# Rotary rotation of q and k cut into single steps on VectorE, the copies of the angles placed earlier, and a convolved pair at the end of the first stage

## The diff under test

The order of the pairs: the two last ones change places, so that the q pair is pair 15 and the "c" pair of C tiles (features 22 and 23) is pair 16.

The rotation: `finish` keeps the taps alone. The product with the cosines becomes `by_cosine` and the sum `rotate`, and DVE's list takes them apart: the product of a behind the combination c12 and the split of the last operand, the product of b and the sum of a behind the split of t3, the sum of b behind c22. On ACT the copy of an "r" tile b stands ahead of `keep_p1`. On SP the exchange of b is issued ahead of the next pair's weights instead of behind them.

The angles: `trig(0)` stands ahead of `hi_b21(1)`, `trig(1)` behind `taken(0)`; the two `turn`s of pair 0 on PE move behind P5 and ahead of P7.

Two pieces of the table of decays move: `table_dt_first` from group 3 to group 4 on DVE, `table_exps` from the end to group 8 on ACT.

The end: weights of z come in three places (`z_2` is new), two of the eight low parts are subtracted on POOL, and the list of the last group is written anew. PE's wait for `conv_done` ahead of z is as it was.

```diff
-         ("r", 2), ("c", 5), ("c", 6), ("c", 7), ("c", 11), ("r", 3))
+         ("r", 2), ("c", 5), ("c", 6), ("c", 7), ("r", 3), ("c", 11))
...
         @block.sync
-            for i in range(1, N_PAIRS):
-                if i < LAST:
-                    load_pair(i + 1)
-                for n in (2 * i - 2, 2 * i - 1):
-                    if not tiles[n].conv and n % 2:
-                        swap(n)
...
-                    if not tiles[n].conv and n % 2:
-                        store_q(n - 1)
-                        store_q(n)
+            for i in range(1, LAST):
+                a, b = tiles[2 * i - 2], tiles[2 * i - 1]
+                if not a.conv:
+                    swap(b.n)
+                load_pair(i + 1)
+                for t in (a, b):
...
+                    if not t.conv:
+                        store_q(t.n)
...
             load_step(0)
-            swap(2 * LAST)
-            swap(2 * LAST + 1)
-            load_step(1)
...
-            for n in (2 * LAST, 2 * LAST + 1):
-                store_q(n)
+            sp.wait_ge(carry.z_lo_done, 6)
+            load_step(1)
+            store_features(2 * LAST)
+            store_features(2 * LAST + 1)
...
         @block.gpsimd
+            for n in (2 * LAST - 2, 2 * LAST - 1):
+                by_sine(n)
+            for k in (6, 7):
+                pool.wait_ge(carry.z_hi_done, k + 1)
+                pool.wait_ge(carry.z_lo_done, 6)
+                pool.tensor_tensor(carry.z_lo[:, k], z_place(3)[:, k - 6], carry.z_hi[:, k].bitcast(F32),
+                                   ALU.subtract).then_inc(carry.z_lo_done, 1)
...
-            for n in (2 * LAST, 2 * LAST + 1):
-                by_sine(n)
...
         @block.scalar
             hi_t2(1)
+            trig(0)
             hi_b21(1)
-            act.wait_ge(cw_in, 16)
-            taken(0)
             act.wait_ge(v_stored, 16)
             act.wait_ge(s1_ready, TH)
             act.activation(s1_hi[:], s1_f[:], ACT.Copy).then_inc(sum_hi_done, 1)
+            act.wait_ge(cw_in, 16)
+            taken(0)
+            trig(1)
             hi_t4(1)
...
-                keep_p1(i)
-                taken(b.n)
-                if i == 1:
-                    trig(0)
-                    trig(1)
+                    keep_p1(i)
+                    taken(b.n)
+                else:
+                    taken(b.n)
+                    keep_p1(i)
...
+                if i == 8:
+                    table_exps()
...
+            for k in range(6):
+                high_z(k)
             taken(2 * i)
+            high_z(6)
+            high_z(7)
...
             taken(2 * i + 1)
+            silu(2 * i)
+            silu(2 * i + 1)
...
         @block.vector
-            def finish(n):
+            def finish(n, taps=range(1, TAPS)):
...
+            def by_cosine(n):
+                t = tiles[n]
                 dve.wait_ge(swapped[t.j], 16 * REP * (t.q_n + 1))
                 dve.wait_ge(trig_out, 2)
                 dve.tensor_tensor(xc[:, t.j], xc[:, t.j], cos_f[:], ALU.mult).then_inc(cos_done, 1)
+
+            def rotate(n):
+                t = tiles[n]
                 dve.wait_ge(cos_done, t.rot_n + 1)
                 dve.wait_ge(sin_done, t.rot_n + 1)
-                dve.tensor_tensor(xc[:, t.j], xc[:, t.j], rot_place(n), ALU.add).then_inc(rot_done, 1)
+                dve.tensor_tensor(xc[:, t.j], xc[:, t.j], xt[:, t.j], ALU.add).then_inc(rot_done, 1)
...
             for i in range(1, LAST):
-                finish(2 * i - 2)
+                a, b = tiles[2 * i - 2], tiles[2 * i - 1]
+                if a.conv:
+                    finish(a.n)
                 if i > 1:
                     c12(i - 1)
                 lo_b22(i)
...
-                if i == 3:
+                if i == 4:
                     table_dt_first()
                 if i == 5:
                     table_dt_rest()
+                if not a.conv:
+                    by_cosine(a.n)
                 lo_t3(i + 1)
-                finish(2 * i - 1)
+                if b.conv:
+                    finish(b.n)
+                else:
+                    by_cosine(b.n)
+                    rotate(a.n)
                 u2_of(i)
                 u3_of(i)
                 c22(i)
+                if not b.conv:
+                    rotate(b.n)
...
             c21(i)
-            for k in range(4, KT):
-                low_z(k)
+            finish(2 * i, range(1, 2))
             c12(i)
+            finish(2 * i, range(2, TAPS))
             dve.wait_ge(carry.g_hi_done, 1)
             dve.tensor_tensor(carry.g_lo[:, 0], carry.g_raw[:, 0], carry.g_hi[:, 0].bitcast(F32),
                               ALU.subtract).then_inc(carry.g_lo_done, 1)
+            finish(2 * i + 1)
...
-            finish(2 * i)
-            finish(2 * i + 1)
...
         @block.tensor
-                if before[0].turns:
-                    turn(a - 2)
                 if i == 1:
                     pe.wait_ge(sum_lo_done, 2)
+                elif before[0].turns:
+                    turn(a - 2)
...
-                if before[1].turns:
+                if i > 1 and before[1].turns:
                     turn(a - 1)
+                if i == 1:
+                    turn(0)
...
                 op(i, 7)
+                if i == 1:
+                    turn(1)
                 product(bank(b, 0), b22(i), (s4_hi, s4_lo), False).then_inc(product_done, 1)
             pe.wait_ge(conv_done, totals["c"])
             for k in range(KT):
-                pe.wait_ge(carry.z_lo_done, k + 1)
+                pe.wait_ge(carry.z_lo_done, k + 1 if k < 6 else KT)
```

More of the change, by code:

```diff
@@ L542, in _ @@
                         sp.dma_start(dst, A[src].partition_broadcast(P)).then_inc(carry.rows_in, 16)
-                if not tiles[2 * i].conv and i < LAST:
+                if not tiles[2 * i].conv:
                     swap(2 * i)
+            swap(2 * LAST - 1)
+            sp.wait_ge(product_done, OPS * (LAST - 1))
             for j in range(2):
                 sp.dma_start(carry.g_raw[:, j], A["w_gate"][j]).then_inc(carry.g_in[j], 16)
-            for q in range(2, 4):
-                load_z(q)
+            load_z(2)
+            store_q(2 * LAST - 2)
+            load_z(3)
+            store_q(2 * LAST - 1)
             for j in range(2):
                 sp.wait_ge(t_stored[j], 16 * totals["k", j])
-                sp.wait_ge(f_stored[j], 16 * totals["f", j])
-                sp.wait_ge(q_stored[j], 16 * (totals["q", j] - 1))
+                sp.wait_ge(f_stored[j], 16 * (totals["f", j] - 1))
             sp.wait_ge(v_stored, 16)
@@ L890, in _, with high_z @@
             hi_b22(i)
-            silu(2 * i - 2)
+            taken(2 * i - 1)
             keep_p1(i)
-            taken(2 * i - 1)
-            silu(2 * i - 1)
-            act.preload_act_table_set("natural_log_exp_and_others")
-            table_exps()
             act.wait_ge(product_done, OPS * (i - 1) + 3)
-            for k in range(KT):
-                q = k // 2
-                act.wait_ge(carry.z_in[q % 2], 16 * (q // 2 + 1))
-                place = carry.z_late[:, k - 4] if q >= 2 else carry.z_raw(q)[:, k % 2]
-                act.activation(carry.z_hi[:, k], place, ACT.Copy).then_inc(carry.z_hi_done, 1)
+            def high_z(k):
+                act.wait_ge(carry.z_in[k // 2 % 2], 16 * (k // 4 + 1))
+                act.activation(carry.z_hi[:, k], z_place(k // 2)[:, k % 2], ACT.Copy).then_inc(carry.z_hi_done, 1)
+            for k in range(6):
+                high_z(k)
             taken(2 * i)
+            high_z(6)
+            high_z(7)
             act.wait_ge(carry.g_in[0], 16)
@@ L1170, in _ @@
             i = LAST
[L1171 removed]
             c12(i - 1)
             lo_b22(i)
[L1174 removed]
+            by_cosine(2 * i - 2)
+            by_cosine(2 * i - 1)
+            rotate(2 * i - 2)
             u2_of(i)
```

70 lines of the change are left out of this document (30 added, 40 removed).

## What the kernel has to compute

```python
u = rms_norm(x, norm_mix_pre_w)
proj = u @ w_in
z, xbc, dt_raw, q, k, v, gate_ssd, gate_attn = _split(proj, IN_SIZES)
xbc = jax.nn.silu(causal_dwconv(xbc, ssd_conv_w, ssd_conv_b))       # width 4; 24 tiles of 128 features
...
cos, sin = rope_tables(positions)                                    # angles of the positions
t1, t2 = tf[..., :half], tf[..., half:]                              # half = 32
jnp.concatenate([t1 * c - t2 * sn, t2 * c + t1 * sn], axis=-1)       # q: 8 tiles, k: 2 tiles of 128 features
```

## Baseline

| what | us |
|---|---|
| median of three runs | 2124.57 |
| the profiled execution | 2123.15 |
| its span | 2121.5 |
| PE busy in the span | 2012.8 (95%) |
| PE busy in 0 to 500 us (`front`) | 413.7 |
| PE busy in 500 to 1100 us (`mixers`) | 591.6 of 600 |
| PE busy in 1100 to 2121 us (`late`) | 1007.4 of 1021 |

### Its profile

How to read it: one execution, slowest core, us unless ns; L and a number is a source line. 1 busy time by engine, 2 the same in 40 slices (tenths; PEclk the granted TensorE clock), 3 DMA queues, 4 the chain that set the end, 5 groups by cost and what they waited for, 6 DMA issues and landing times. The chain is left out here.

```text
span 2121.5 us, 26999 instructions
## 1 busy us (share of the span) xinstructions
PE 2012.8 (95%) x9612; PEld 1628.4 (77%) x9612; DVE 1342.1 (63%) x1814; ACT 966.4 (46%) x1813; POOL 596.1 (28%) x443
## 2 busy tenths in 40 slices
PE   6788889798999999999999999999999999999997
PEld 6676768686777777777768888888888888888886
DVE  6767866675676665666643444568878777753533
ACT  5533434354565565565552222445444443444532
POOL 6433232215444444444410000015222222100000
PEclk9898999898999999999999999999999999999999
DMA  4233234246445334343453533321222122356453
GB/s 154 80 109 119 80 112 150 89 130 190 126 136 151 112 117 151 108 148 117 127 208 129 184 131 138 125 90 60 90 89 89 62 87 89 128 179 199 115 150 94
DMA packets 168396, 262.00 MB, mean 123 GB/s; under 512 B 18656, under 2 KB 109152, under 8 KB 168288
## 3 DMA queue, kind: packets, MB, share of 16 engines
q1 hardware_dynamic: 129568, 208.15, 30.8%
q0 software_dynamic: 8368, 30.94, 4.2%
q10 hardware_dynamic: 30352, 21.50, 3.1%
HBM read 191.73 MB, written 63.57 MB: 120 GB/s over the span
## 5 line engine op out<-in xcount | busy, mean ns | idle before, releaser
L2771 DVE TENSOR_TENSOR lt_d_lo<-lt_w_raw,lt_d_hi 128x640 fp32r<-128x640 f32 (+1 forms) x62 | 55.3, 892 | 133.2 <-ACT lt_d_hi L2470 132.9
L1517 POOL TENSOR_TENSOR mx_seg<-mx_seg,mx_cbm 128x1024 f32<-128x1024 f32 x31 | 75.1, 2421 | 171.2 <-ACT mx_seg L1614 171.2
L162 PE MATMUL ps_zg<-u_hi,g_hi 128*128 128x512 f32 x256 | 109.1, 426 | 0.0
L162 PE MATMUL ps_zg<-z_w,u_hi 128*128 128x512 f32 x256 | 103.8, 406 | 3.7 <-DVE z_w L1693 3.7
L2470 ACT ACTIVATE lt_d_hi<-lt_w_raw 128x640 fp32r<-128x640 f32 (+1 forms) x62 | 49.1, 792 | 118.4 <-PE lt_ps L164 98.8
L2341 POOL TENSOR_TENSOR lt_t_f<-lt_w_raw 128x512 f32<-128x512 f32 x21 | 29.1, 1386 | 261.3 <-DVE lt_t_lo L2699 259.8
L164 PE MATMUL ps_zg<-u_hi,g_lo 128*128 128x512 f32 x256 | 101.4, 396 | 0.0
L163 PE MATMUL ps_zg<-u_lo,g_hi 128*128 128x512 f32 x256 | 101.1, 395 | 0.0
L164 PE MATMUL ps_zg<-z_w,u_lo 128*128 128x512 f32 x256 | 100.3, 392 | 0.0
L163 PE MATMUL ps_zg<-z_w,u_hi 128*128 128x512 f32 x256 | 99.8, 390 | 0.0
L2428 ACT ACTIVATE lt_t_hi<-lt_t_f 128x512 fp32r<-128x512 f32 x84 | 52.5, 628 | 99.8 <-PE lt_ps L164 61.6
(11 more groups left out here) (552 smaller groups left out, 6639.4 us busy)
## 6 DMA issues: line engine op xcount, KB each, us to landing
lt_w_raw<-in_w_up SPq DMA_DIRECT2D x44, 512.0 KB, 4.6
work<-acs_s SPq DMA_DIRECT2D x32, 512.0 KB, 4.2
lt_sig<-gate_s SPq DMA_DIRECT2D x24, 512.0 KB, 3.5
lt_w_raw<-in_w_down SPq DMA_DIRECT2D x32, 384.0 KB, 3.2
ff_s<-lt_fo SPq DMA_DIRECT2D x21, 512.0 KB, 5.5
tok_s<-fr_xt SPq DMA_DIRECT2D x20, 512.0 KB, 3.2
lt_w_raw<-in_w_down SPq DMA_DIRECT2D x32, 320.0 KB, 3.0
g_raw<-in_w_gate SPq DMA_DIRECT2D x16, 512.0 KB, 7.0
```

What stands on the lines that cost most here:

```text
L162: pe.matmul(dst, s_hi, m_hi, start=first, stop=False, skip_group_check=onto)
L1517: pool.tensor_tensor(seg[:], (carry.a_row[:, 0] if opening else seg[:]), cbm[:].unsqueeze(1).to_broadcast([P, HPG, P]), ALU.mult).then_inc ...
L2771: dve.tensor_tensor(down_w(m)[1][:, 0:n], w_raw[:, m % 2, 0:n], down_w(m)[0][:, 0:n].bitcast(F32), ALU.subtract).then_inc(dw_lo_done, 1)
```

## Expected

PE, busy 95%, bounds the kernel; only `front` has idle time to win, mostly P6 waiting for u3. 16.8 + 1.0 - 1.5 - 3.3 = 13.0 us less than 2123.15, or 2110; median forecast 2111, range 2092 to 2123.

## Timing with the edit

Change in run time: -0.72%.

The changed kernel takes 2108.54 us, the median of four runs (2106.82 to 2111.71), against 2124.61 for the kernel before, run beside it: a ratio of 0.9928, 95% interval 0.991 to 0.9945. The forecast was 2111 with a range of 2092 to 2123.

A forecast was written before the change was run, and what follows sets the result against it.

The forecast's parts named there:

- holes of groups 3, 5, 9, 12: PE's waits in front of P6 for DVE's u3 shrink but stay at 5 to 8 us; 16.8 us won.
- angles, at P3: Group 1: the hole still ends at 98 by tile 0's taps; only the sines' turn leaves it, 1.0 us won.
- group 4: table_dt_first on DVE now stands ahead of the split of t3, delaying P6; 1.5 us lost (0 to 2.5).
- end of `front`: Group 16: PE waits 11 us in front of z for all taps; 4.6 us lost.
- start of `mixers`: The 5 us of low clock there may go, since PE comes to the barrier at work; 1.3 us won.
- The chain of the load: In groups 3, 5, 9, 12, P6 follows the weights' landing through POOL and DVE in turns, 10.4 us in group 9.
- first rival: The four holes in front of P6 vanish because the exchanges alone count; 50 us less, 2073; chance 0.08.
- the third (DVE keeps SBUF): DVE holds SBUF between operations, taking t1 and t2 off the chain, 2.6 us per group; 2101; chance 0.14.
- The reason for group 3: Most of group 3's 6.3 us gain was put down to table_dt_first leaving DVE's list there.
- SP's order: Weights issued behind the exchange of b on SP start 2.7 us later per group, so the load bounds the chain.
- second rival: Loads land later behind eight exchange transfers; from 4.2 us on the four gains are gone; 2128 median; chance 0.12.
- three signs of being wrong: Split of t3 before b's exchange lands, PE entering z without a gap, or a new hole in groups 6 to 11.

The follow-up runs named there:

- e9: The changed kernel with group 1's cosine and sine copies on ACT and PE's turns of pair 0 back in their old places; 2111.24 us, one run.
- e2: The changed kernel with POOL's sine product of b moved behind t1, t2 and t4 of the next pair; 2102.49 us (ratio 0.9904).
- e4b: The changed kernel with, in groups with a rotation, both sine products ahead of t3 and DVE's rotation, u2, u3, c22 ahead of its split; 2092.92 us.
- e8: The changed kernel with e1, e5 and e4b, u2 and u3 ahead of a's sum, later z weights, and the dt table spread over more groups; 2071.08 us.
- e6: The changed kernel with table_dt_first back in group 3, ahead of the cosine product of a; 2106.03 us, one run.
- e3: The changed kernel with SP issuing the next pair's weights ahead of the exchange of b, as before the change; 2107.13 us (ratio 0.993).
- e5: The changed kernel with, in group 1, tile 0's copy ahead of the cosines' copy and its taps ahead of the last low parts; 2105.65 us.
- e1: The changed kernel with PE's wait ahead of z only for the copy of tile 31, not all taps; 2102.83 us (ratio 0.9904).

## Afterwards

### Why the prediction was right, and where it was not

| term | predicted | measured |
|---|---|---|
| holes of groups 3, 5, 9, 12 | 6.3 + 3.8 + 2.0 + 4.7 = 16.8 won | 6.16 + 4.98 + 2.56 + 4.85 = 18.5 |
| angles, at P3 | 1.0 won | 1.9 (e9) |
| group 4 | 1.5 lost | 1.49 |
| end of `front` | 4.6 lost | 6.3 |
| start of `mixers` | 1.3 won | 1.9 |
| sum, us of span | 13.0 | 13.8 |

The measured terms add up to 14.5. The start of group 1 was 0.7 earlier and the stage `late` 0.5 longer. The distances between the groups' starts show the other 0.9. By its end group 1 had won 1.2 and not 1.9. Behind its hole (P6 to the next P1) group 3 took 1.4 less than before (6.93 for 8.38), groups 5 and 12 took 0.8 and 0.7 more, and group 4 was longer by 1.7 and not 1.5.

That the sum came within 0.8 of the span is in part luck. The holes gave 1.7 more than predicted and the end took 1.7 more, and these two terms cancel.

- **The chain of the load.** Right, and shown: the landing of the weights to P6 took 10.0 us in groups 3, 9 and 12 where the sum said 10.4, and 10.4 in group 5 where it said 11.4, because POOL's t3 was held there by 0.4 us (1.65 for 1.29) and not by one. e2 moved the chain by the 1.0 that a POOL instruction of 1.3 us in place of one of 2.3 in the turns gives. e4b and e8 show the other half: without the weights in front the holes of groups 3 and 9 are all but gone, and in e8, with nothing else in front either, all four. In group 3 the close term (6.16 for 6.3) hides three errors: the issue came 3.9 us later and not 2.7, the load took 5.5 and not 6.1, the chain 10.0 and not 10.4. The first rival's condition (exchanges alone) is thus not what the change has, and the third (DVE keeps SBUF) is out by the earlier trace rows and by e2. What the Trainium skill says (SBUF — State Buffer, section "SBUF: two separate sides"), that the one that holds the shared ports has them for its whole instruction, agrees: 2.10 us for a split that takes 0.69 alone. Who follows it does not say; the rows show turns.
- **The reason for group 3.** Wrong. "Most of it because table_dt_first left this list" does not stand e6: with the table back in the list, the hole is 7.58, no larger. With the exchange of a ahead, DVE waits 7.35 us for t3 there, and the table fits in. The gain is the new order's; moving the table only cost the 1.49 in group 4.
- **SP's order.** The prediction charged 2.7 us per group for issuing the weights behind the exchange of b. The issue was 2.6 to 3.9 later than before against P5's end, but e3, which undoes it, wins no more than 0.9 of holes in all. Loads that run beside the exchanges take longer. The second rival did not come: behind the eight transfers the loads took 4.3 to 6.0 us, where they took 4.5 to 6.8 before.
- **The angles.** At P3 the size was low, 1.0 for 1.9; over the whole group 1.2 were won, within what the group differs between runs. That the taps of tile 0 bound the hole was right (e5).
- **The end.** The mechanism was right and the size 1.7 short. The hole in front of z was 12.33, not 11, mainly because the low part of g took 2.57 us on DVE and not the 1.22 of the earlier trace rows: POOL's subtraction of a_row held SBUF from 462.43. And z ran behind its hole at 0.50 for 5.59 us, until 474.87, which costs 2.8; the sum had 2.2 for that. But the same end takes 0.2 to 2.1 us less in the seven other profiles that have it (41.9 to 43.8 for 44.0), so 4.2 to 6.1 lost: the 4.6 lies inside, and the 1.7 is no more than one run differs from another. `mixers` took 1.9 us less than before, and 2.5 to 3.5 less in those seven. e1 shows that the hole in front of z is the wait.
- **The signs.** None of the three signs of being wrong came: POOL's sine product of b, which needs the exchange, stands ahead of the split of t3; PE waits in front of z; and in groups 6 to 11 no hole of 0.3 us or more is new.

### What to carry to other kernels

Work out a hole as a chain from the transfer that starts it, instruction by instruction, with every DVE instruction on SBUF charged for the POOL instruction that stands beside it; such a sum, from the landing to P6, held to 0.4 us in three groups here and to 1.0 in the fourth. What is taken out of a wait is worth only what the next thing in the same list allows, so ask of each waiting instruction whether what stands ahead of it hangs on the same event; here the rotation stood behind a split that needed the weights, and e4b shows what putting it ahead gives. And test by an undo before writing down why a part wins: the table's move was taken for most of the largest gain and was a loss of 1.5 us.

### What the runs showed of the hardware that was not expected

- Issuing a load sooner did not land it as much sooner: 2.5 to 3.9 us in the issue became 0.9 to 1.5 at the landing in three groups and -0.4 in the fourth (e3), since the load of 512 KB then took 5.6 to 9.1 us beside the exchanges in place of 4.3 to 6.0.
- A DVE instruction with one SBUF operand is held by POOL as well: in e6 one of the table's 128x256 scalar operations, 0.29 us in the others, took 2.40 at 140.73, while POOL's sine product of a ran. An operation on two operands of the same size takes 0.42 there. The Trainium skill (SBUF — State Buffer, section "SBUF: two separate sides") counts an operation in a two-port mode among those that need the shared pair. The hold in these rows agrees, if this operation runs in such a mode, which no run here shows. DVE and POOL in e6:

```profile
140.73 2.40 DVE L1098 TENSOR_SCALAR fr_t<-fr_t 128x256 f32<-128x256 f32 x1
...
140.59 2.39 POOL L652 TENSOR_TENSOR fr_xt<-fr_xt,fr_sin_f 128x1024 f32<-128x1024 f32 x1 [9.53 <-DMA fr_xt<-fr_xc]
```

- The stretch at 0.50 behind the same hole of 6.04 us was 6.83 us long in one run and 10.24 in another. Behind holes of 6.03 to 6.08 us the same 24 matmuls took 6.96 to 8.49 us in six runs, so a hole's price in clock differs by up to 1.5 us from run to run.
